# A hybrid encoder block on eight cores: another order of the fillers in the transform stage, silu(z) in other buffers, weights stored in column blocks

**Profiler page.** One profiled execution on the slowest core, in us unless ns is written; L12 is line 12 of the kernel. 1 busy time (PEld: TensorE's weight loads), 2 busy tenths in 40 slices (PEclk: granted clock), 3 DMA queues, 4 the chain that ended last, 5 costly groups with the idle time before them and its releaser, 6 DMA issues.

```text
span 1091.6 us, 15731 instructions; the slowest of 8 cores (1084.2 to 1091.6 us)
## 1 busy us (share of the span) xinstructions
PE 965.2 (88%) x5548; PEld 541.6 (50%) x5600; DVE 687.5 (63%) x771; ACT 449.7 (41%) x669; POOL 124.4 (11%) x136
## 2 busy tenths in 40 slices
PE   1497599979989989998998998999889999999997
PEld 0342268634448753445874444876334444444343
DVE  3877738995865998574899577499922222222277
ACT  2975643423663434565342376343412211222143
POOL 4447000010000010000001000000100001333200
PEclk9798889999999998999998999999899999999999
DMA  8922503178211319320126721111696507013097
GB/s 271 221 62 24 73 20 71 42 176 148 62 25 59 74 55 201 116 38 21 60 53 167 147 72 25 47 53 43 175 223 196 77 1 137 18 17 61 21 258 262
DMA packets 57909, 105.65 MB, mean 97 GB/s; under 512 B 3747, under 2 KB 40421, under 8 KB 55528
## 3 DMA queue, kind: packets, MB, share of 16 engines
q1 hardware_dynamic: 19790, 80.41, 23.0%
q0 software_dynamic: 36448, 23.60, 17.5%
q10 hardware_dynamic: 1594, 0.64, 0.3%
HBM read 110.92 MB, written 17.30 MB: 117 GB/s over the span
## 4 chain that ended last, share of the span: by engine, by line
PE 71%; DVE 13%; issue 6%; DMA 4%; ACT 4%; ACTq 1%; DVEq 0%; POOLq 0%
PE ps L465 68%; DMA s_AR<-w_pool_out 2%; DMA s_pbs<-pool_bs 2%; DVE s_AR L1188 1%; DVE s_AR L1263 1%; DVE s_HT L1147 1%; DVE s_AR L1294 1%; DVE s_AR L1254 1%; DVE s_AR L1256 1%; DVE s_AR L1255 1%; ACT s_AR L913 1%; PE ps L650 1%; PE ps L533 1%; DVE s_AR L1285 1%; DVE s_AR L1219 1%
## 5 line engine op out<-in xcount | busy, mean ns | idle before, releaser
L465 PE MATMUL ps<-s_AR 128*128 128x256 bf16 (+1 forms) x2285 | 348.2, 308 | 6.8 <-ACT s_AR L913 3.5
L465 PEld LDWEIGHTS ps<-s_AR 128*128 128x128 bf16 x2304 | 225.1, 98 | 118.5 <-issue 9.0
L465 PE MATMUL ps<-s_HT,s_AR 128*128 128x512 bf16 x1024 | 234.9, 382 | 14.3 <-ACT s_AR L896 8.0
L465 PE MATMUL ps<-s_HT,s_PW 128*128 128x512 bf16 x768 | 191.1, 405 | 25.5 <-ACT s_AR L947 17.8
L465 PEld LDWEIGHTS ps<-s_HT,s_AR 128*128 128x128 bf16 x1024 | 100.3, 98 | 138.7 <-issue 21.0
L465 PEld LDWEIGHTS ps<-s_HT,s_PW 128*128 128x128 bf16 x768 | 77.7, 103 | 127.8 <-issue 52.9
L1188 DVE SCALAR_TENSOR_TENSOR s_AR<-s_AR,s_cw 128x1536 f32<-128x1536 f32 x96 | 123.8, 1330 | 17.6 <-ACT s_AR L907 12.3
L1363 DVE TENSOR_TENSOR s_AR<-ps,s_AR 128x512 bf16<-128x512 f32 x32 | 22.1, 691 | 91.6 <-PE ps L465 91.6
L1370 DVE TENSOR_TENSOR s_AR<-ps,s_AR 128x512 f32<-128x512 f32 x32 | 22.1, 691 | 88.4 <-PE ps L465 88.4
L1178 DVE TENSOR_TENSOR s_AR<-ps,s_AR 128x512 bf16<-128x512 f32 x64 | 41.6, 690 | 37.9 <-PE ps L465 37.2
L465 PE MATMUL ps<-s_PW,s_AR 128*128 128x512 bf16 x246 | 59.0, 379 | 2.5 <-DMA s_AR<-w_pool_out 2.1
(11 more groups left out here) (118 smaller groups left out, 1063.2 us busy)
## 6 DMA issues: line engine op xcount, KB each, us to landing
s_AR<-ftab SPq DMA_DIRECT2D x32, 512.0 KB, 3.8
s_AR<-itab SPq DMA_DIRECT2D x16, 1024.0 KB, 13.2
s_AR<-x SPq DMA_DIRECT2D x16, 512.0 KB, 19.3
s_PW<-w_in POOLq DMA_DIRECT2D x16, 512.0 KB, 10.8
s_PW<-x SPq DMA_DIRECT2D x16, 512.0 KB, 8.0
out<-s_PW SPq DMA_DIRECT2D x16, 512.0 KB, 6.2
s_AR<-w_in POOLq DMA_DIRECT2D x8, 512.0 KB, 25.9
yhs<-s_AR SPq DMA_DIRECT2D x4, 1024.0 KB, 5.6
```

The costliest lines, as they stand in the source:

```text
L465: last = e.matmul(out, lhsT=l, rhs=r, start=(start and i == 0), stop=(stop and i == len(pairs) - 1))
```

**Starting point.**

- median of 3 runs: 1094.42 us (1093.75 to 1095.19)
- the profiled execution: time: 1093.12 us
- its span on the slowest core: 1091.6 us (cores: 1084.2 to 1091.6)
- TensorE busy: 965.2 us, 88%
- VectorE busy: 687.5 us, 63%
- ScalarE busy: 449.7 us, 41%
- mean granted TensorE clock, slowest core: 0.958
- software DMA queue (weights): 36448 packets, 23.60 MB, 17.5% of 16 engines

**Reference program.**

```python
h = rms_norm(x, g_norm)
proj = h @ w_in + b_in                       # 8192 columns
hy_in, hy_z, pl_in, pl_z, gates = split(proj)   # 3072, 1024, 1024, 1024, 2048 (sigmoid)
x0, x1, v = centred_short_conv(hy_in, conv_w, conv_b)      # 3 taps along the rows
v = bidir_long_conv(v * x1, k_fwd, k_bwd, hyena_d)         # FFT of length 4096, product, inverse
y_h = v * x0 * silu(hy_z)
y_p = multiscale_pool_mixer(pl_in, pool_w, pool_b, pool_scale) * silu(pl_z)
merged = gates_0 * (y_h @ w_hyena_out) + gates_1 * (y_p @ w_pool_out)
out = rms_norm(x + merged @ w_out, g_final)
```

**Modification.** In each quarter the program order of TensorE, ScalarE and VectorE changes as shown. silu(z) leaves the `sz` pair: for cc = 0 it goes over the padded rows `pb0` of x0 once their taps are done, for cc = 1 over the negated filters once the last `sines` is done. The transposes of v*x1 use four banks instead of two. The weights w_in, w_hyena_out, w_pool_out and w_out are laid out by the host in blocks of 128 columns, so that a partition reads contiguous stretches of 4 KB; the tiles in SBUF take the same block order.

```diff
-    win_d = din("w_in", [D, 8192])
+    win_d = din("w_in", [64, 128, D])
...
+        def zg(cc, r):
+            return arf(1024 * r, 512) if cc else prow(pb0, r)
...
             def u_transpose(q, cc):
...
-                    if n >= 2:
-                        e.wait_ge(u_cp, n - 1)
+                    if cc:
+                        e.wait_ge(u_cp, n - 3)
                     for k in range(4):
-                        t = e.transpose(out=bank_bf(g % 2)[:, k * 128:(k + 1) * 128],
+                        t = e.transpose(out=bank_bf(g)[:, k * 128:(k + 1) * 128],
...
 # TensorE, one quarter
                 x0_proj(q, 0, range(4))
                 u_transpose(q, 0)
-                z_proj(q, 0, range(4))
+                z_proj(q, 0, range(2))
                 u_transpose(q, 1)
+                z_proj(q, 0, range(2, 4))
                 cosines(q, 0)
-                pool_in(q, range(0, 2))
+                pool_in(q, range(0, 1))
                 sines(q, 0)
-                pool_in(q, range(2, 4))
+                pool_in(q, range(1, 5))
                 cosines(q, 1)
-                pool_in(q, range(4, 7))
+                pool_in(q, range(5, 6))
                 sines(q, 1)
+                x0_proj(q, 1, range(4))
+                cosines(q, 2)
+                pool_in(q, range(6, 7))
+                sines(q, 2)
                 pool_in(q, range(7, 8))
                 pool_band(q, range(0, 4))
-                cosines(q, 2)
+                cosines(q, 3)
                 pool_band(q, range(4, 8))
-                x0_proj(q, 1, range(0, 2))
-                sines(q, 2)
-                x0_proj(q, 1, range(2, 4))
-                cosines(q, 3)
-                z_proj(q, 1, range(0, 3))
                 sines(q, 3)
-                z_proj(q, 1, range(3, 4))
+                z_proj(q, 1, range(4))
                 pool_out(q, range(8))
                 inverse(q)
...
 # ScalarE: silu(z)
-                if cc == 0 and r < 2:
-                    if q:
-                        e.wait_ge(p_yp, 8 * q)
-                else:
-                    e.wait_ge(x_gg, n - 1)
-                e.activation(out=sz(n), in_=bank(4 + r), func=AF.Silu, ...)
+                if r == 0:
+                    if cc == 0:
+                        e.wait_ge(x_cv, 8 * q + 4)
+                    else:
+                        e.wait_ge(f_s, 12 * (q + 1))
+                e.activation(out=zg(cc, r), in_=bank(4 + r), func=AF.Silu, ...)
...
                 u_copy(q, 0)
+                u_copy(q, 1)
+                copy_cu(q, 0)
                 silu(q, 0, 0)
                 silu(q, 0, 1)
-                u_copy(q, 1)
+                copy_ck(q, 0)
                 silu(q, 0, 2)
                 silu(q, 0, 3)
-                copy_c(q, 0)
...
                 copy_s(q, 3)
-                silu(q, 1, 2)
-                silu(q, 1, 3)
+                for r in range(4):
+                    silu(q, 1, r)
                 pool_gate(q, range(8))
...
 # VectorE
                 x0_conv(q, 0)
-                gate_product(q, 0, range(4))
                 cos_level1(q, 0)
-                for fc in range(3):
+                for fc in range(4):
                     sin_level1(q, fc)
                     level2(q, fc)
+                    if fc == 0:
+                        gate_product(q, 0, range(4))
                     products(q, fc)
-                    cos_level1(q, fc + 1)
+                    if fc < 3:
+                        cos_level1(q, fc + 1)
+                    else:
+                        pool_product(q, range(0, 1))
                     spectrum(q, fc)
+                    if fc == 3:
+                        pool_product(q, range(1, 2))
                     back(q, fc)
-                x0_conv(q, 1)
-                sin_level1(q, 3)
+                    if fc == 1:
+                        x0_conv(q, 1)
+                pool_product(q, range(2, 4))
                 gate_product(q, 1, range(0, 2))
-                level2(q, 3)
+                pool_product(q, range(4, 6))
                 gate_product(q, 1, range(2, 4))
-                products(q, 3)
-                pool_product(q, range(0, 2))
-                spectrum(q, 3)
-                pool_product(q, range(2, 4))
-                back(q, 3)
-                pool_product(q, range(4, 8))
+                pool_product(q, range(6, 8))
```

More of the change, by code:

```diff
@@ L114, in build_program @@
     hd_d = din("hyena_d", [1, D])
-    who_d = din("w_hyena_out", [D, D])
+    who_d = din("w_hyena_out", [8, 128, D])
     pw_d = din("pool_w", [4, 256, 256])
     pbs_d = din("pool_bs", [128, 16])
-    wpo_d = din("w_pool_out", [D, D])
-    wout_d = din("w_out", [D, D])
+    wpo_d = din("w_pool_out", [8, 128, D])
+    wout_d = din("w_out", [8, 128, D])
     gf_d = din("g_final", [1, D])
@@ L131, in build_program @@
     out_d = nc.dram_tensor("out", [L, D], F32, kind="ExternalOutput").ap()
[L133 to L136, removed]
+    win_v, who_v, wpo_v, wout_v = (w.rearrange("b p k -> p b k") for w in (win_d, who_d, wpo_d, wout_d))
     with ExitStack() as st:
@@ L354, in ws3 @@
         def ws3(i):
-            return ws(i).rearrange("p (j n) -> p j n", j=8)
+            return ws(i).rearrange("p (b j n) -> p b j n", b=4, j=8)
         def cols(v, c0):
-            return v[:, :, c0:c0 + 512]
+            return v[:, c0 // 128:c0 // 128 + 4, :]
         ws_src = [cols(win_v, 7168), cols(wpo_v, 0), cols(win_v, 7680), cols(wpo_v, 512),
@@ L520, in u_proj @@
                         e.wait_ge(u_ev, n - 3)
-                    group(bank(r), [(wu[:, w, j, cc * 128:(cc + 1) * 128], hTr[:, j, r])
+                    group(bank(r), [(wu[:, w, cc, j, :], hTr[:, j, r])
                                     for j in range(8)]).then_inc(u_mm, 1)
@@ L543, in x0_proj @@
                     if cc == 1:
-                        e.wait_ge(p_be, n + 1)
-                    group(bank(4 + r), [(wx[:, 0, j, cc * 128:(cc + 1) * 128], hTr[:, j, r])
+                        e.wait_ge(p_ie, 8 * q + (5, 6, 3, 4)[r])
+                    group(bank(4 + r), [(wx[:, 0, cc, j, :], hTr[:, j, r])
                                         for j in range(8)]).then_inc(x_mm, 1)
@@ L551, in z_proj @@
                     e.wait_ge(x_ev, n + 1)
-                    group(bank(4 + r), [(wx[:, 1, j, cc * 128:(cc + 1) * 128], hTr[:, j, r])
+                    if cc == 1:
+                        e.wait_ge(p_be, 8 * q + 5 + r)
+                    group(bank(4 + r), [(wx[:, 1, cc, j, :], hTr[:, j, r])
                                         for j in range(8)]).then_inc(z_mm, 1)
@@ L624, in pool_in @@
                         e.wait_ge(z_sl, n + 1)
+                    elif k < 6:
+                        e.wait_ge(p_ie, n - 3)
                     else:
-                        e.wait_ge(p_ie, n - 3)
+                        e.wait_ge(x_ev, 8 * q + 1 + k)
                     for i in range(2):
-                        m = group(bank(4 + k % 4)[:, 256 * i:256 * (i + 1)],
-                                  [(hT[:, j, (2 * k + i) * 128:(2 * k + i + 1) * 128], wl[:, j, :]) for j in range(8)])
+                        m = group(bank(4 + k % 4)[:, 256 * i:256 * (i + 1)].rearrange("p (b n) -> p b n", b=2),
+                                  [(hT[:, j, (2 * k + i) * 128:(2 * k + i + 1) * 128], wl[:, :, j, :]) for j in range(8)])
                     m.then_inc(p_in, 1)
@@ L639, in pool_band @@
                         e.wait_ge(p_ie, 8 * (q + 1))
+                        e.wait_ge(x_ev, 8 * q + 6)
                     else:
@@ L667, in pool_out @@
                         e.wait_ge(p_sz, n - 1)
-                    group(bank(b0), [(wz[:, j, dc], hTr[:, j, r]) for j in range(8)]).then_inc(p_z, 1)
+                    group(bank(b0), [(wz[:, dl, j, :], hTr[:, j, r]) for j in range(8)]).then_inc(p_z, 1)
                     if k >= 2:
@@ L736, in gate_p @@
                     e.wait_ge(g_sg, n - 3)
-                group(bank(2 * (n % 4) + 1), [(ws3(2 * half)[:, j, dcl * 128:(dcl + 1) * 128], hTr[:, j, tb])
+                group(bank(2 * (n % 4) + 1), [(ws3(2 * half)[:, dcl, j, :], hTr[:, j, tb])
                                               for j in range(8)]).then_inc(g_g, 1)
@@ L747, in out_p @@
                     e.wait_ge(g_m1, n - 3)
-                group(bank(2 * (n % 4)), [(ws3(2 * half + 1)[:, j, dcl * 128:(dcl + 1) * 128], yp[:, j, tb * 512:(tb + 1) * 512])
+                group(bank(2 * (n % 4)), [(ws3(2 * half + 1)[:, dcl, j, :], yp[:, j, tb * 512:(tb + 1) * 512])
                                           for j in range(8)]).then_inc(g_o, 1)
@@ L758, in gate_h @@
                     e.wait_ge(g_sg, 29 + n)
-                group(bank(2 * (n % 4) + 1), [(ws3(4 + 2 * half)[:, j, dcl * 128:(dcl + 1) * 128], hTr[:, j, tb])
+                group(bank(2 * (n % 4) + 1), [(ws3(4 + 2 * half)[:, dcl, j, :], hTr[:, j, tb])
                                               for j in range(8)]).then_inc(h_g, 1)
@@ L771, in out_h @@
```

(43 more changed lines are left out.)

40 lines of the change are left out of this document (19 added, 21 removed).

**Predicted.** TensorE, busy 88% of the span, and VectorE, nearly level in the transform stage, were taken as the bound. 4 us over four quarters plus 2.1 us at the end, about 6 us, gave 1088.4 us, between 1078 and 1097.

**Effect.** The edit saved 1.0% of the run time.

The changed kernel takes 1083.65 us (median; the kernel before 1094.09 us beside it). The ratio is 0.9897, with a 95% interval from 0.988 to 0.9913: 10.4 us by the medians, or 1.0%, faster. The forecast was 1088.4 us. On the chip of the first four experiments the cores of one die often ran at a lower granted clock, which left wide intervals there; so the experiments are read by stretches of the traces, as medians of the eight cores.

What follows compares the result with a forecast made beforehand.

Steps and rivals of the forecast that it cites:

- The front: Start of each quarter: transpose waits of 3.2 and 0.8 us and slow matmuls go; first cosines near 500, not 506.7.
- VectorE as the limit of the transform stage: Transform stage: second butterfly level starts 8.7 us earlier, about 513.7; nearly the same work follows, last way-back ends near 600.
- The idle spots: TensorE idles some 4 us before the last cosines, and from about 598.5 to 602 before group 6 of pool_out.
- The step that failed by size: End of each quarter's transforms: inverse starts at 607.6 instead of 608.6, 1 us a quarter, 4 us in all.
- The step that failed by sign: End of the kernel: w_pool_out load, released earlier and in larger packets, no longer holds TensorE, 2.1 us gained.
- The layout: Weight loads: larger packets named only for the w_pool_out load at the end, within its 2.1 us; none in the quarters.
- The new order of the fillers: Transform stage: the 4.4 us wait before pool_out goes, but last sines still end near 578.5 and z adds 7 us.
- The strongest way to the other side: Both idle spots bring slow matmuls, slow sines delay VectorE, each quarter loses 1.5 us: about 1098 us; slower given 0.17.

Runs made afterwards that it cites:

- the first four experiments: New order, old weight layout: 0.9869; old kernel, new layout: 1.0097; changed kernel, old fillers: 0.9882; changed kernel, third and fourth slabs after the pool reload: no ratio.

**Why the prediction was right, and where its terms were off.**

The forecast was 6 us faster, 1088.4 us in a range of 1078 to 1097; measured were 1083.65 us, 10.4 us faster. The direction and the main mechanism were right. Two terms of the sum were wrong, in opposite directions: the quarters gained 15.7 us where 4 us were forecast, and the end of the kernel lost 6.9 us where a gain of 2.1 us was forecast. That errors of 11.7 and 9.0 us nearly cancel, and the total came so close, is luck.

The main cause of the gain is the front of each quarter. TensorE no longer waits there for ScalarE to copy the transposes out of two banks: the stretch from the end of an inverse to the next first cosines fell from 60.7 to 53.8 us, and with the transposes put back on two banks, all else changed, the wait of 3.21 us was back, the stretch was 58.3 us, and the profiled execution took 1100.12 us instead of 1083.66.

The front. Forecast: first cosines 6.7 us earlier, by the waits of 3.2 and 0.8 us and the slow matmuls behind them (at the lower granted clock, eight take up to 3.57 us instead of 1.89). Measured: 6.9 us in each of the last three quarters, 5.2 us in the first. Right. With the new front and the old order of the fillers the front was 53.8 us as well.

VectorE as the limit of the transform stage. Forecast: the second butterfly level starts 13.7 us after the first cosines, and the last way-back ends "near 600", 100 us after them. Measured: 13.97 us and 98.2 us (494.21 to 592.44). The mechanism holds, and the 100 was a slip in the sum: the forecast's own terms are 607.9 less 8.7 us for the earlier start less two products of 0.65 us, which is 597.9, or 97.9 us after the first cosines. What hangs on VectorE was forecast late by the same two microseconds.

The idle spots. Forecast: some 4 us before the last cosines, the end of the last sines 78.5 us after the first cosines, and TensorE at a stand before group 6 of `pool_out` for 3.5 us, until 102 us after them, because the group needs silu 4 of the pool gate, and that needs the pool product two behind the last way-back. Measured: 2.67 us, 76.7 us (494.21 to 570.92), and a wait of 3.02 us that ends at 99.8 us. The mechanism is shown: with products two and three put ahead of the way-back the wait vanished, and the kernel took 1075.57 us, 0.9808 of the kernel before instead of 0.9897.

The step that failed by size: "the inverse starts at 608 to 609 ... I take 607.6: 1 us a quarter". In the same count, from first cosines taken at 500, it starts at 604.1 to 604.5 on the median core, so 3.1 to 3.5 us earlier. Some 2 us of them are the slip in VectorE's sum, which had group 6 wait until 102 us instead of 99.8. The rest is slow matmuls behind that wait, which the forecast took for more likely than not. Of the 24 stretches of the last three quarters on eight cores only 6 had them there and are 105.8 us long; the others are 104.1 to 104.5. In those 24, TensorE stood for 3.0 us before group 6 only 11 times, and slow matmuls followed 6 times. In the other 13 the last sines had already run slow (7.1 to 8.0 us instead of 5.40), TensorE came to group 6 later, and its wait there shrank to 0.9 to 1.4 us, with nothing slow behind it. Over four quarters the forecast gave 4 us; measured were 25.9 us at the fronts less 10.2 us in the transform stretches, or 15.7 us.

The step that failed by sign: "the w_pool_out load ... should no longer hold TensorE: 2.1 us". That wait did go away, but the reload of the pool branch came in its place: the tail from the last inverse to the last matmul grew from 279.2 to 286.1 us. Of these 6.9 us 3.7 us lie before the first matmul of the pool branch's output projection (`out_p`), which waits for the reload, and 1.5 us are slow matmuls behind that wait (3.36 us for the first eight instead of 1.89 on the slowest core). The last 1.7 us are in the last projection, and that they come of the reload is not shown. The forecast asked only when the weight slabs would land, and not what they share the DMA engines with. The reload, issued 5.7 us behind the first slab (773.25 against 767.60 on the slowest core; before, 786.51 against 786.42), takes 25.6 us to landing instead of 17.2. With the order alone it took 22.4 us, with the layout alone 23.6 us; with two of the three slabs held back until it had landed it took 13.9 us, and the tail was 278.9 us. So the head start of the slabs and their larger packets both count. The page "DMA: Bandwidth & Descriptors" of the Trainium skill says, in its section on queues, rings and completion order, that each DMA engine takes turns between the queues that have work for it, a whole packet at a time. By that rule larger packets of one queue make the other wait longer for its turn, if the packets that the profile counts grow as the page's packets do; the trace agrees in direction: with the layout alone the mean packet of the weight queue grew from 0.65 to 1.83 KB (23.60 MB over 36448 and 12896 packets) and the reload's landing from 17.2 to 23.6 us, although that queue's load was no larger.

The layout. The forecast gave it no part in the quarters, and the kernel with the layout alone shows none there (60.8 and 101.7 to 102.0 us). As a whole it costs here: on its own the ratio to the kernel before is 1.0097 (interval 1.0028 to 1.0166), and about 0.6%, or 7 us, in executions in which no core's mean granted clock was 0.95 or less. The tail is 3.5 us of that (282.7 instead of 279.2 us); the start is 1.4 us longer (63.7 instead of 62.3 us to the first x1 and v matmul), and so is the stretch from there to the first cosines (88.7 instead of 87.3 us). The six kernels with the column blocks have that first matmul at 63.1 to 64.3 us, the two with rows at 62.3 us, so this too goes with the layout; its cause is open. The order of work without the layout had a tail of 279.8 us instead of 286.1: by these stretches the layout is the part of the change that is better left out.

The new order of the fillers. It was forecast to be worth little, and as it stands it is worth nothing in the transform stage: with the old fillers behind the new front the stretch was 103.6 us, with the new ones 104.1. (With the pool products two and three ahead of the way-back the new ones give 100.9 to 102.8 us.) With the old ones a wait of 5.02 us inside `pool_out` with slow matmuls behind it cost nothing, since VectorE's way-back ended later still.

The strongest way to the other side had each quarter lose 1.5 us: slow matmuls at both idle spots, and slow sines that delay VectorE in turn. The slow matmuls came: of the 32 quarters on eight cores 16 had them in the last cosines and 21 in the last sines, and each quarter had them in at least one of the three places. What did not come is the delay of VectorE, so that step of the argument was wrong. Behind sines of 5.40 us the last way-back of the last three quarters ended 98.2 to 98.3 us after the first cosines, behind sines of 7.07 us too, and at 98.6 us in the four quarters with the slowest (7.9 us). TensorE lost the time in the sines and waited that much less for silu 4, which hangs on VectorE. Once that wait was gone, with products two and three ahead of the way-back, the same slow sines cost 1.7 us in full: 102.6 us instead of 100.9. In the changed kernel no quarter was longer than 105.8 us, and 105.8 with a front of 53.8 is still 2.8 us less than 60.7 with 101.7.

**What to carry to other kernels.**

Where two engines' chains end within a microsecond of each other, a wait taken out early in the stage is worth what both chains can move, so follow both from that wait to the end of the stage, and look for small work behind the long chain that the other engine's buffers wait for: two products of 0.65 us moved ahead of the last way-back were worth 10 us in four quarters here. A slow stretch of one engine is free as long as a wait for the other stands behind it; it must be counted once that wait is taken out. Before weights are loaded earlier or in larger packets, list what else is in flight at that time; a load that nobody changed can become the one that is waited for. Where a short burst of one engine goes through two buffers that a busier engine empties, widening it over free banks can be worth more than a new order of the work.

**What the runs showed of the hardware.**

Slow matmuls do not follow each wait of the same length. In the changed kernel (slowest core) TensorE waits 2.67 and 3.64 us in the third quarter, and the matmuls behind both run at full speed (24 of 256 columns in 2.78 us, 48 in 5.40 us); behind the same wait of 3.64 us in the fourth quarter 48 take 7.07 us. Behind the wait of 3.02 us of the third quarter eight take 3.18 us instead of 1.89. The wait of 3.21 us between the transposes was followed by slow matmuls in 24 of 24 fronts of the kernel before, and in 4 of 24 with the transposes on two banks in the changed order. Longer and shorter ones were of one kind: behind the waits inside `pool_out` of 4.44 us (before) and of 5.0 to 5.4 us (old fillers behind the new front) the eight matmuls took 3.2 to 3.57 us in 32 of 32 quarters each; behind the 21 waits of 0.9 to 1.4 us before group 6 in the changed kernel none were slow. The last projection starts behind a wait of 2.31 us in the kernel before and in the changed one, and it takes 55.4 us on seven cores before and 57.1 us on all eight after. The granted clock of core 1, in stretches around that wait, before and after (us, busy time of each engine, clock, DMA share, GB/s):

```profile
1020.00:1024.00 4.00, 1.69 (x9) 0.64 (x8) 0.69 (x1) 0.00 (x0) 2.30 (x2) 1.00 0.00 0
1024.00:1030.00 6.00, 6.00 (x30) 2.70 (x29) 1.23 (x1) 1.73 (x3) 0.00 (x0) 1.00 0.15 38
```

```profile
1010.00:1016.00 6.00, 3.69 (x11) 1.21 (x10) 0.69 (x1) 0.00 (x0) 2.31 (x2) 0.75 0.01 3
1016.00:1020.00 4.00, 4.00 (x19) 1.80 (x18) 1.22 (x1) 0.15 (x1) 0.00 (x0) 0.95 0.00 0
```

The same wait left the clock at 1.00 in one and brought its mean to 0.75 of full speed, so a part of it at the lower level of 1.2 GHz, in the other. The page "TensorE: Matmul & The Clock Gate" of the Trainium skill (Part 1) says that the clock gate watches activity on a period of its own, which does not start with the kernel; by that rule, as this text reads it, a wait this short would lower the clock or not by where it falls. The rows agree in that the same wait does either, without showing the period. Why the wait falls badly on all eight cores after and on one before stays open; with two slabs held back it was 55.4 us on five cores. Such a wait is best entered into a forecast as a chance and not as a fixed cost: it is 1.7 us here each time it strikes.

A load of 3 MB took between 13.5 and 28.1 us to land in these kernels, with nothing changed in the load itself, only in what ran beside it.
